# Sparse attention scores of the prompt as three products of high and low parts, in the place of one f32 product

## What was changed

`q_t` and `k_t` become `q_hi` and `k_hi` in fp32r, still written by ScalarE. VectorE writes `q_lo` and `k_lo`, what the banks hold less the high parts (`take_low`, new), behind the copy of ScalarE. The score of a chunk is the sum of three fp32r products in the same bank: high with high, high with low, low with high, each for both heads in turn. A copy's bank is free when its low part is made. The low parts lie where the third value buffer of the samples will be; that buffer is loaded when the last score of the stage is done, and not in the last pair of heads.

```diff
-    q_t, k_t = sb("q_t", [P, ROWS]), sb("k_t", [P, ROWS])
+    q_hi, k_hi = sb("q_hi", [P, ROWS], F32R), sb("k_hi", [P, ROWS], F32R)
+    q_lo, k_lo = loads.low_parts
...
-                if i >= 1:
+                if 1 <= i <= LAST:
                     loads.load_values(sp, i - 1, numbers[(i - 1) % 2])
...
                 load_ahead(i)
+            sp.wait_ge(dotted, dots_before[NG])
+            loads.load_values(sp, LAST, numbers[LAST % 2])
             store(PAIRS - 1)
...
-                    pe.wait_ge(qk_out if what == "copy" else masked, k + 1)
+                    pe.wait_ge(qk_low if what == "copy" else masked, k + 1)
...
-                pe.wait_ge(qk_out, len(QK) * i + max([0, 2, 4][t // 4], [1, 3, 4][last_key]) + 1)
+                pe.wait_ge(qk_low, len(QK) * i + max([0, 2, 4][t // 4], [1, 3, 4][last_key]) + 1)
                 for c, _, _, hh, a, w in two:
                     bank_free(c)
-                for c, _, _, hh, a, w in two:
-                    pe.matmul(banks[c % NS][:, 0:w], q_t[half(hh), t * P:(t + 1) * P], k_t[half(hh), a:a + w],
-                              start=True, stop=True).then_inc(dotted, 1)
+                for n, (q, key) in enumerate(((q_hi, k_hi), (q_hi, k_lo), (q_lo, k_hi))):
+                    for c, _, _, hh, a, w in two:
+                        ins = pe.matmul(banks[c % NS][:, 0:w], q[half(hh), t * P:(t + 1) * P], key[half(hh), a:a + w],
+                                        start=n == 0, stop=n == 2)
+                        if n == 2:
+                            ins.then_inc(dotted, 1)
...
+            def take_low(i, b):
+                what, t0, n = QK[b]
+                c = copies_of[i, b]
+                dve.wait_ge(qk_out, len(QK) * i + b + 1)
+                if b == 0 and i:
+                    dve.wait_ge(dotted, dots_before[i * NT])
+                at = slice(t0 * P, (t0 + n) * P)
+                if what in ("q", "both"):
+                    ins = dve.scalar_tensor_tensor(q_lo[:, at], banks[c % NS][:, 0:n * P], HD ** -0.5,
+                                                   q_hi[:, at].bitcast(F32), ALU.mult, ALU.subtract)
+                if what in ("k", "both"):
+                    from_k = P if what == "both" else 0
+                    ins = dve.tensor_tensor(k_lo[:, at], banks[c % NS][:, from_k:from_k + n * P],
+                                            k_hi[:, at].bitcast(F32), ALU.subtract)
+                ins.then_inc(qk_low, 1)
+
+            for b in range(len(QK)):
+                take_low(0, b)
             for n in range(NG + USE_LAG + 1):
                 if n < NG:
                     mask(n)
                 if 1 <= n <= NG:
                     divide(n - 1)
+                i, t = divmod(n, NT)
+                if t == NT - 1 and i + 1 < PAIRS:
+                    for b in range(len(QK)):
+                        take_low(i + 1, b)
...
-        self.values = [sb(f"values{r}", [P, PAGES, WB]) for r in range(self.RING)]
+        self.values = [sb(f"values{r}", [P, PAGES, WB]) for r in range(self.RING - 1)]
+        with ExitStack() as before_last:
+            self.low_parts = [before_last.enter_context(nc.sbuf_tensor(f"sp_{n}_lo", [P, ROWS], F32R, side="right", align_bytes=64))
+                              for n in "qk"]
+        self.values.append(sb(f"values{self.RING - 1}", [P, PAGES, WB]))
```

More of the change, by code:

```diff
@@ L1419, in sparse @@
     NG = PAIRS * NT
+    LAST = loads.RING - 1
     QK = [("q", 0, 4), ("k", 0, 4), ("q", 4, 4), ("k", 4, 4), ("both", 8, 1)]
@@ L1458, in sparse @@
     v_in = [sem(f"v_in{b}") for b in range(2)]
-    qk_turned, qk_out, dotted, masked, lowest, powered, parted, shared, turns, turns_out, used, o_out = (
-        sem(x) for x in ("qk_turned", "qk_out", "dotted", "masked", "lowest", "powered", "parted", "shared", "turns",
+    qk_turned, qk_out, qk_low, dotted, masked, lowest, powered, parted, shared, turns, turns_out, used, o_out = (
+        sem(x) for x in ("qk_turned", "qk_out", "qk_low", "dotted", "masked", "lowest", "powered", "parted", "shared", "turns",
                          "turns_out", "used", "o_out"))
@@ L1611, in take_qk @@
                 if what in ("q", "both"):
-                    ins = act.activation(q_t[:, at], banks[c % NS][:, 0:n * P], ACT.Copy, scale=HD ** -0.5)
+                    ins = act.activation(q_hi[:, at], banks[c % NS][:, 0:n * P], ACT.Copy, scale=HD ** -0.5)
                 if what in ("k", "both"):
                     from_k = P if what == "both" else 0
-                    ins = act.activation(k_t[:, at], banks[c % NS][:, from_k:from_k + n * P], ACT.Copy)
+                    ins = act.activation(k_hi[:, at], banks[c % NS][:, from_k:from_k + n * P], ACT.Copy)
                 ins.then_inc(qk_out, 1)
```

## The program it belongs to

```python
logits = jnp.einsum('bqhd,bqkhd->bhqk', q, k_sel).astype(jnp.float32) * (HEAD_DIM ** -0.5)
logits = jnp.where(valid[:, None], logits, -jnp.inf)
p = jax.nn.softmax(logits, axis=-1)
return jnp.einsum('bhqk,bqkhd->bqhd', p.astype(v.dtype), v_sel)
```

## The kernel as it stood

| what | us |
|---|---|
| median of 3 runs | 2306.14 (2304.88 to 2307.22) |
| profiled execution, span | 2304.3 |
| TensorE busy | 2137.6 (93%) |
| VectorE busy | 1382.9 (60%) |
| ScalarE busy | 762.0 (33%) |
| sparse stage, from its first turn of q to its last copy of the output | 885.4 to 1049.1 |
| first product of samples' probabilities and values | 1085.8 |

### Profiler output for the unedited kernel

The page is one execution under the profiler, slowest core; times in us unless marked ns, Lnnn a source line. Parts: engine busy times, 40 slices in busy tenths (PEclk is TensorE's granted clock), DMA queues, the critical chain, the costliest instruction groups (busy, mean ns, idle before and its releaser), DMA issues. The chain is left out here.

```text
span 2304.3 us, 36433 instructions
## 1 busy us (share of the span) xinstructions
PE 2137.6 (93%) x13337; PEld 1764.0 (77%) x13337; DVE 1382.9 (60%) x2408; ACT 762.0 (33%) x1430; POOL 165.5 (7%) x220
## 2 busy tenths in 40 slices
PE   6888999999998988998887989899999999999995
PEld 6735888888885555656566878899999999999994
DVE  6378787555684565674445444356565665756656
ACT  4173101112117886774334332222221212212122
POOL 0000000000004551001340000000000000000000
PEclk9999999999998999999998999999999999999997
DMA  4411222222223202634997340110111101111002
GB/s 163 126 39 63 87 83 106 105 82 84 85 67 95 61 10 74 191 130 172 369 392 251 137 146 1 50 56 28 55 41 41 55 27 55 33 48 55 27 22 91
DMA packets 179410, 218.92 MB, mean 95 GB/s; under 512 B 28828, under 2 KB 119324, under 8 KB 178140
## 3 DMA queue, kind: packets, MB, share of 16 engines
q1 hardware_dynamic: 164612, 187.69, 25.0%
q0 software_dynamic: 8320, 27.27, 3.1%
q10 hardware_dynamic: 6360, 2.38, 0.4%
HBM read 181.17 MB, written 36.13 MB: 94 GB/s over the span
## 5 line engine op out<-in xcount | busy, mean ns | idle before, releaser
L2703 DVE TENSOR_TENSOR x_all<-x_all,ff_down 128x512 f32<-128x512 f32 x396 | 269.7, 688 | 159.5 <-PE ff_down L2608 159.4
L558 PE MATMUL pr_acc<-pr_w_hi,h_hi 128*128 128x512 f32 x720 | 283.1, 393 | 8.0 <-PEq L838 8.0
L559 PE MATMUL pr_acc<-pr_w_lo,h_hi 128*128 128x512 f32 x720 | 283.0, 393 | 0.0
L560 PE MATMUL pr_acc<-pr_w_hi,h_lo 128*128 128x512 f32 x720 | 282.8, 393 | 0.0
L990 DVE TENSOR_SCALAR_CACHE_REDUCE bi_flags<-scores,bi_thr 128x384 bf16<-128x384 f32 (+6 forms) x231 | 215.9, 993 | 1.2
L2593 PE MATMUL ff_up<-m_hi,up_hi 128*128 128x368 f32 x528 | 175.4, 332 | 2.0 <-PEq L2391 2.0
L480 ACT ACTIVATE pr_staged<-pr_acc 128x512 f32<-128x512 f32 x72 | 43.2, 599 | 404.4 <-PE pr_acc L560 404.4
L2595 PE MATMUL ff_up<-m_hi,up_lo 128*128 128x368 f32 x528 | 174.8, 331 | 0.0
L2594 PE MATMUL ff_up<-m_lo,up_hi 128*128 128x368 f32 x528 | 174.7, 331 | 0.0
L2594 PE MATMUL ff_up<-m_lo,ff_up_hi 128*128 128x368 f32 x528 | 174.2, 330 | 0.0
L2593 PE MATMUL ff_up<-m_hi,ff_up_hi 128*128 128x368 f32 x528 | 173.6, 329 | 0.0
(11 more groups left out here) (282 smaller groups left out, 4208.9 us busy)
## 6 DMA issues: line engine op xcount, KB each, us to landing
out_proj<-pr_staged SPq DMA_DIRECT2D x90, 256.0 KB, 2.0
up_raw<-in_w_up SPq DMA_DIRECT2D x44, 512.0 KB, 5.0
w_raw<-in_w_in SPq DMA_DIRECT2D x10, 2048.0 KB, 8.3
sa_keys<-in_cache_k_a SPq DMA_DIRECT2D x64, 256.0 KB, 5.4
sa_keys<-in_cache_k_b SPq DMA_DIRECT2D x64, 256.0 KB, 6.9
sa_values<-in_cache_v_b POOLq DMA_DIRECT2D x56, 256.0 KB, 7.2
sa_values<-in_cache_v_a POOLq DMA_DIRECT2D x48, 256.0 KB, 6.7
ff_down_raw<-in_w_down SPq DMA_DIRECT2D x22, 512.0 KB, 3.4
```

The lines of the kernel that those rows point to most:

```text
L558: pe.matmul(out, hi[:, c, at], w_hi[s][:, c, 0:width], start=c == 0, stop=False)
L559: pe.matmul(out, hi[:, c, at], w_lo[s][:, c, 0:width], start=False, stop=False)
L560: ins = pe.matmul(out, lo[:, c, at], w_hi[s][:, c, 0:width], start=False, stop=c == KC - 1)
L2703: dve.tensor_tensor(at, at, down[n][:], ALU.add).then_inc(down_added.sem, 1)
```

## A guess before measuring

TensorE, the fullest engine of the sparse stage, was taken to set its time unless VectorE took its place. 2306.1 - 7.5 (shorter products) + 3.5 (low parts), with nothing for the late load, gave 2302.1 us; range 2296 to 2308.

## On the chip

The kernel needs nearly the same time, 0.19% more.

The changed kernel takes 2312.11 us (median of 18 runs, 2307.73 to 2314.70), the kernel before 2306.45 us (18 runs, 2304.70 to 2314.11). The ratio is 1.0019, with a 95% interval of 1.0012 to 1.0026: slower by 0.2%, where 2302.1 us was forecast.

What follows compares the result with a forecast made beforehand.

Steps and rivals of the forecast that it cites:

- The low parts cost at most 1.4 us at each change, part of it hidden: +3.5 us.: Head pair changes: low parts on VectorE delay the first score by 1.4 us, four times, +5 at most, +3.5 counted.
- Three products take 0.8 us for 1.06, 0.26 less, 11 us in all.: Scores on TensorE: three overlapping fp32r products replace the f32 one, 0.26 us less per 512-wide pair, -11 us over 44.
- Two thirds of it count, since VectorE is nearly full in the late tiles.: Late tiles: with four masks a tile beside the division on VectorE, only -7.5 of the -11 us counts.
- That TensorE was busy 35.2 of 38 us: Stretch of the fourth head pair: TensorE fullest, VectorE busy 27.5 us, so time taken from TensorE's stream should shorten the stage.
- The late load costs nothing.: Late value load: goes into a stretch with DMA at 0.07, data first used after 1085, so no cost.
- The rival named, that the heads do not overlap in fp32r (2325 us),: Scores: six products take 1.40 us for 1.06, +15 us plus the low parts' 4; chance of any slower result 0.17.

## Review

### Why the prediction was wrong

The prediction said 2302.1 us, faster by 4 us; it was 2312.1, slower by 0.2%. The gain and the cost that it named were both there, but it counted the gain about three times too large, and one cost, larger than the one that it named, was missing.

**The main cause: each change of head pair became 2.57 us longer, 7.7 us in all for three, while the tiles in between gained only some 2 us. The larger part of the 7.7 us is TensorE at half clock behind the waits for the low parts.** Before, the first three tiles of a head pair took 13.70 us; after, 16.27 (one execution of each). With one f32 product per score as before, but with the low parts made and waited for, the kernel took 2312.8 us: the whole loss without a single fp32r product. With three products, but low parts for the first head pair alone, it took 2306.3, as before the change.

- *"The low parts cost at most 1.4 us at each change, part of it hidden: +3.5 us."* The wait came out where it was forecast: TensorE idle 0.87 us ahead of the fifth group of turns of q and k, and 0.85 us ahead of the first score, which started 1.1 us later. In the kernel with one f32 product and the low parts made, at the one change where the clock did not fall, the three tiles were 1.03 us longer. The count was off: there are three changes, and the start of the first head pair, counted as a fourth, lost only 0.5 us (from its first turn to its first row maximum 5.86 us for 5.38); four times 1.4 is also 5.6 and not 5. These slips are small beside what failed: TensorE's clock was not in the step. Behind these waits the granted clock was 0.50 (the lower of its two levels, 1.2 GHz) for 3.4 us at all three changes, while TensorE was busy. Eight turns took 1.63 us for 1.09, and the products behind them 2.83 for 1.75: 1.6 us a change, more than the wait itself. With the two idle stretches filled by turns that nobody needs, the clock stayed at 1.00 at all three changes, those three tiles took 14.8 to 14.9 us, and the kernel 2304.2 in the place of 2312.1. The one-f32-product kernel, filled in the same way, had no fall at the changes either and took 2306.4 in the place of 2312.8. The stretches make the fall likely, not certain: unfilled, it came behind 6 of the 9 changes of three kernels, and with them filled behind none of 6. The Trainium skill, "TensorE: Matmul & The Clock Gate", section "What's actually happening", says that the gate has two settings and is set by how busy the engine has been of late; the traces agree (0.50 and 1.00, nothing lasting between). Its section "A second HAM failure mode: psum-queue depth-cycling" tells of a kernel in which short idle times between groups of products made the clock swing; the clock here fell behind stretches of 0.85 to 1.30 us, at 6 of 9 changes.
- *"Three products take 0.8 us for 1.06, 0.26 less, 11 us in all."* The products of the two heads do overlap in fp32r, as was assumed. But the second pair of them starts 0.34 us behind the first, and the next work 0.32 us behind the third, so the next work started 0.89 us behind the first product, not 0.8: the stream gains 0.17 on a 512-wide pair, 7.5 us for 44 of them.
- *"Two thirds of it count, since VectorE is nearly full in the late tiles."* About a third did, and VectorE was not nearly full: 4.4 of the 6 us from 1026 to 1032, and 5.0 of the next 6. A tile 7 or 8 has about two such pairs, 0.34 us less of stream, and came out 0.15 shorter (5.50 to 5.35, 5.75 to 5.60); tiles 3 to 8 together went from 25.6 to 24.9 us. The reason is read from the order of the work in the trace. TensorE turns the probabilities ahead of the second chunk's score, and must wait for VectorE's division; VectorE masks the second chunk only behind that score, and was idle for it 1.35 us in tile 7. So one score of a tile is in a loop of the two engines, and the other, made while VectorE is still masking and dividing, is not: its saving became a longer wait. TensorE's idle time ahead of the turns, put down to the division, went from 6.9 to 9.7 us over the stage. Leaving out a product bears it out: 0.46 us less of stream in a tile, and 0.24 less of time (5.35 to 5.11). That TensorE was busy 35.2 of 38 us had been taken for a sign that its stream sets the pace; the busy time holds modelled ends, and does not say which of two scores is waited for.
- *"The late load costs nothing."* Right: with the load put late alone, the kernel took 2305.3 us, where the kernel before took 2306.6 beside it.
- *The rival named, that the heads do not overlap in fp32r (2325 us),* did not happen. The kernel became slower in a way that no sentence had.

The sum, from the first to the last row maximum of the stage in the two profiled executions: waits 3 x 1.03 = +3.1, by the one f32 kernel; clock at the three changes, the rest of 2.57 us each, 3 x 1.54 = +4.6; tiles 3 to 8 of three head pairs -1.85, against pairs without a fall; tiles 1 to 8 of the first head pair -0.1, a fall of the clock at 893 to 896 us included; the kernel before had one fall of its own in the third pair, which cost it 1.3 us and is not there after, -1.3. That is 4.45 us, as measured (151.43 - 146.98); the 0.5 us at the start of the stage come before it. The split between wait and clock is an estimate, as the 1.03 us come from another kernel.

What stays open: why the clock falls in some executions and places and not in others. Behind equal idle stretches (0.97 and 0.85 us) it fell in some cases and not in others. It stayed at 1.00 behind a single one of 1.8 us. And it fell at the border of tiles 2 and 3, or within 0.6 us behind it, with no idle stretch of that kind: twice with low parts for one pair, and once each in the kernel before, with two products, and with three products filled. Over the timed runs the mean clock was 0.971 before, 0.968 after, 0.968 with low parts for one pair only, 0.970 with the f32 product and low parts made, 0.970 with three products and the stretches filled, 0.972 with one f32 product and the stretches filled, and 0.967 with two products. The kernels with fp32r products have the lower clock, and filling brings back 0.002. In the 31 runs of the kernel before on one chip a line through time and clock has 1.6 us for 0.001; it would put some 4.8 of the changed kernel's 5.7 us on the clock. That is an estimate from a line through scattered points; it gives only 1.6 of the 6.2 us that the kernel with the f32 product and low parts made lost.

### What to carry to other kernels

When a step is put behind another one at the change of a phase, count the idle time that it gives TensorE, and then look what the next few microseconds of its work would cost at half clock; here, where the clock fell, that was more than the wait. Where one is making TensorE's work shorter, find which product the other engine waits for, and in what order the queue holds it behind something that itself waits; only that product's share is gained. An in-between experiment is cheap: fill the gap with work that nobody needs, and see whether the kernel gets faster.

### What the runs showed of the hardware that was not expected

- Two idle stretches of 0.87 to 1.30 and 0.85 us, with 1.3 us from the start of the work between them to the start of the work after, were followed by some 3.4 us at a granted clock of 0.50 at 6 of 9 changes of head pair. With 0.20 to 0.24 and 0.16 us in their place the clock stayed at 1.00 at all 6. In the kernel before, one stretch of 0.63 us at the same place was followed by 1.00 all three times, and in the kernel with the late load alone one of 1.8 us elsewhere was, too.
- The clock also fell where TensorE had no long idle stretch: with low parts for one pair it fell at 976 us, after ten microseconds of which TensorE was busy for 0.83 to 1.00 each. The busy share did not show what was coming.
- Two fp32r products of 64 rows each, on the two halves of the rows and in two banks, take 0.23 us together at 512 columns, as far apart as single products of 128 rows start in the projections (601.06 and 601.29 us).
